# Sixteen weight sums of the out-projection formed by DMA in HBM in channel tiles 1 to 5

## The edit

The signs of two products are turned so that four of the five weight combinations are sums (products 0, 1, 4 and 6) and one a difference (product 3); the signs come back in the accumulation. The sixteen blocks of those four sums (four products of four blocks, 8 MB) are written to HBM. GpSimd issues eight copies of 1 MB (512 rows of 2 KB, HBM to HBM) and eight DMAs that add the other quarter to them, at two places of each channel tile from 1 to 5. The steps of the four products then load one block each, and GpSimd's `weight_sum` stays for product 3 alone. GpSimd forms all eight operand sums of product 1; VectorE's `odd_sums` are gone.

```diff
-PRODUCTS = [((0, 0), ALU.add, (0, 1)), ((0, 1), ALU.subtract, (1, 1)), ((1, 1), None, None),
-            ((0, 0), ALU.add, (1, 1)), ((1, 0), ALU.add, (1, 1)), ((0, 0), None, None),
-            ((1, 0), ALU.subtract, (0, 0))]
+PRODUCTS = [((0, 0), ALU.add, (0, 1)), ((0, 1), ALU.add, (1, 1)), ((1, 1), None, None),
+            ((0, 0), ALU.subtract, (1, 1)), ((1, 0), ALU.add, (1, 1)), ((0, 0), None, None),
+            ((1, 0), ALU.add, (0, 0))]
...
+PRESUMMED = [p for p, (_, op, _) in enumerate(PRODUCTS) if op is ALU.add]
+SUM_PARTS = 2 * len(PRESUMMED)
...
-    if _op is not None:
+    if _op is ALU.subtract:
         BLOCKS.append((_s, 1, _b))
...
+    w_sums = nc.dram_tensor("w_sums", [len(PRESUMMED), KT * P, HT * P], F32, kind="Internal").ap()
...
+                if s // HT in PRESUMMED:
+                    e = s % HT
+                    src = w_sums_v[PRESUMMED.index(s // HT), :, :, e * P:(e + 1) * P]
+                else:
+                    e = m * HT + s % HT
+                    src = w_out_v[:, (1 - h) * KT:(2 - h) * KT, e * P:(e + 1) * P]
+                sp.dma_start(OUT_STAGE[i % N_STAGE], src).then_inc(wo_loaded[i % N_STAGE], 16)
...
+            sp.wait_ge(sums_added, 16 * SUM_PARTS)
             load_out(0)
...
+            def sum_part(j):
+
+                q, r = j // 2, j % 2 * (KT * P // 2)
+                first, _, second = PRODUCTS[PRESUMMED[q]]
+                rows = w_out.rearrange("d n e -> (d n) e")
+                of = [rows[(1 - h) * KT * P + r:(1 - h) * KT * P + r + KT * P // 2, m * HT * P:(m + 1) * HT * P]
+                      for m, h in (first, second)]
+                return w_sums[q, r:r + KT * P // 2], of
+
+            def presum(j):
+
+                if j > 0:
+                    pool.wait_ge(sums_copied, 16 * min(j, SUM_PARTS))
+                if j < SUM_PARTS:
+                    total, of = sum_part(j)
+                    pool.dma_start(total, of[0]).then_inc(sums_copied, 16)
+                if j >= 2:
+                    total, of = sum_part(j - 2)
+                    pool.dma_start(total, of[1], accum_op=ALU.add).then_inc(sums_added, 16)
...
                     lo_of(0, c, W_GR, WSLOT["gr"])
+                    if not last:
+                        presum(2 * c - 2)
                     add_one(c + 1)
...
                     gate_low(c)
+                    if not last:
+                        presum(2 * c - 1)
                     y_part(c - 1)
...
                 i, op = FIRST_BLOCK[s], PRODUCTS[s // HT][1]
-                if op is not None:
+                if op is ALU.subtract:
                     for b in (i, i + 1):
...
                 if p == 1:
-                    if k % 2 == 1:
-                        return
                     if k == 0:
...
                 i = FIRST_BLOCK[s]
-                if PRODUCTS[s // HT][1] is None:
+                if PRODUCTS[s // HT][1] is not ALU.subtract:
                     act.wait_ge(wo_loaded[i % N_STAGE], 16 * (i // N_STAGE + 1))
...
-            def odd_sums(ks):
-                for k in ks:
-                    TT(b_of(1, k), y_r(k, 0), y_r(k, 1), ALU.add).then_inc(b_sum_v, 1)
-
-            odd_sums((1, 3))
             next_operand_low(-1)
...
-                if s == 0:
-                    odd_sums((5, 7))
```

More of the change, by code:

```diff
@@ L180, in weight_sums @@
 def weight_sums(s):
-    return sum(PRODUCTS[u // HT][1] is not None for u in range(s + 1))
+    return sum(PRODUCTS[u // HT][1] is ALU.subtract for u in range(s + 1))
 def copies(s):
@@ L195, in b_sums @@
 def b_sums(p):
-    return sum(KT // 2 if q == 1 else KT for q in range(p) if q in (1, 2, 3, 5, 6))
+    return KT * sum(q in SUMMED for q in range(p))
 SUMMED = (1, 2, 3, 5, 6)
@@ L467, in build @@
         wo_loaded = [sem(f"wo_loaded{i}") for i in range(N_STAGE)]
+        sums_copied = sem("sums_copied")
+        sums_added = sem("sums_added")
         wo_added = sem("wo_added")
         b_sum = sem("b_sum")
-        b_sum_v = sem("b_sum_v")
         b_high = sem("b_high")
@@ L494, in build @@
         w_out_v = w_out.rearrange("d (h k p) e -> p (d h k) e", h=2, p=P)
+        w_sums_v = w_sums.rearrange("q (k p) e -> q p k e", p=P)
         xp_v = x_prompt.rearrange("b t d -> (b t) d")
@@ L641, in load_out @@
                         sp.wait_ge(late_los, LATE_OUT + u + 1)
-                e = m * HT + s % HT
-                sp.dma_start(OUT_STAGE[i % N_STAGE], w_out_v[:, (1 - h) * KT:(2 - h) * KT, e * P:(e + 1) * P])\
-                    .then_inc(wo_loaded[i % N_STAGE], 16)
+                if s // HT in PRESUMMED:
[5 more added lines that the diff above has]
+                sp.dma_start(OUT_STAGE[i % N_STAGE], src).then_inc(wo_loaded[i % N_STAGE], 16)
             def load_silu(h):
@@ L886, in operand_sum @@
                 elif p == 2:
[L887 to L890, removed]
+                    pool.wait_ge(b_sum, k + 1)
                     TT(b_of(2, k), y_r(k, 0), y_cv(k, 0), ALU.subtract).then_inc(b_sum, 1)
@@ L1744, in operand_high @@
                 if p == 1:
-                    act.wait_ge((b_sum, b_sum_v)[k % 2], k // 2 + 1)
+                    act.wait_ge(b_sum, k + 1)
                 elif p in (2, 3, 5, 6):
@@ L1799, in _ @@
                 elif p == 3:
-                    A(two(c_half(HT + ei, 1)), got, ACT.Copy).then_inc(c_copied, 1)
+                    A(two(c_half(HT + ei, 1)), got, ACT.Copy, scale=-1.0).then_inc(c_copied, 1)
                 if s >= FINAL:
@@ L2158, in add_product @@
                     dve.wait_ge(c_added, additions(s - HT))
-                    TT(two(c_half(ei, 0)), two(c_half(ei, 0)), got, ALU.add).then_inc(c_added, 1)
+                    TT(two(c_half(ei, 0)), two(c_half(ei, 0)), got, ALU.subtract if p == 2 else ALU.add)\
+                        .then_inc(c_added, 1)
                 elif p == 4:
@@ L2166, in add_product @@
                     TT(two(c_half(ei, 1)), two(c_half(ei, 1)), got, ALU.add).then_inc(c_added, 1)
-                    TT(two(c_half(lower, 1)), two(c_half(lower, 1)), got, ALU.add).then_inc(c_added, 1)
+                    TT(two(c_half(lower, 1)), two(c_half(lower, 1)), got, ALU.subtract).then_inc(c_added, 1)
                 elif p == 6:
@@ L2205, in _ @@
             out_low(1)
-            dve.wait_ge(yr_in[0], 16)
-            dve.wait_ge(yc, KT)
-            dve.wait_ge(st_out, 16 * 6)
-            def odd_sums(ks):
-                for k in ks:
-                    TT(b_of(1, k), y_r(k, 0), y_r(k, 1), ALU.add).then_inc(b_sum_v, 1)
-            odd_sums((1, 3))
             next_operand_low(-1)
```

## What the kernel has to compute

```python
xn = rms_norm(x, pre_g)
u = jnp.einsum('btd,de->bte', xn, w_in)                    # 1024 -> 5120
xr, gr, cv_v, cv_g, gc = jnp.split(u, [D_RG, 2 * D_RG, 2 * D_RG + D_CV, 2 * D_RG + 2 * D_CV], axis=-1)
...
y_r = hr * jax.nn.silu(gr)
...
y_c = (jnp.einsum('btc,ce->bte', v, cv_w2) + cv_b2) * jax.nn.silu(gc)
y = jnp.einsum('btm,md->btd', jnp.concatenate([y_r, y_c], axis=-1), w_out)   # 2048 -> 1024
return x + rms_norm(y, post_g), ...
```

## The kernel as it stood

| | |
|---|---|
| median of 3 runs | 800.86 us (800.84 to 801.07) |
| the profiled execution: time, span | 801.16 us, 799.4 us |
| TensorE matmul busy | 782.3 us (98%) |
| VectorE busy | 670.5 us (84%) |
| ScalarE busy | 422.0 us (53%) |
| GpSimd busy | 385.4 us (48%) |
| mean granted TensorE clock | 0.995 of full speed |
| DMA, mean over the span | 103 GB/s |

### Its profile

One profiled execution on the slowest core, in us unless ns is written; L12 is line 12 of the kernel. 1 busy time (PEld: TensorE's weight loads), 2 busy tenths in 40 slices (PEclk: granted clock), 3 DMA queues, 4 the chain that ended last, 5 costly groups with the idle time before them and its releaser, 6 DMA issues. The chain is left out here.

```text
span 799.4 us, 12801 instructions
## 1 busy us (share of the span) xinstructions
PE 782.3 (98%) x5206; PEld 766.0 (96%) x5206; DVE 670.5 (84%) x566; ACT 422.0 (53%) x663; POOL 385.4 (48%) x216
## 2 busy tenths in 40 slices
PE   8999999999999999999999999999999899999996
PEld 6999999999999999999999989999998899999995
DVE  6789999999998968968977988982529999799794
ACT  6621365366366356356447579943514334566652
POOL 5423436437527526636636834010137895489220
PEclk9999999999999999999999999999999999999998
DMA  8311210311220220220220210413388553554684
GB/s 281 88 54 53 85 49 27 107 53 38 84 63 26 84 76 26 80 79 26 81 79 26 80 55 26 162 55 107 84 269 251 158 159 106 158 158 135 187 258 147
DMA packets 111404, 82.37 MB, mean 103 GB/s; under 512 B 3179, under 2 KB 101483, under 8 KB 111362
## 3 DMA queue, kind: packets, MB, share of 16 engines
q1 hardware_dynamic: 110432, 80.68, 32.9%
q0 software_dynamic: 928, 1.12, 0.5%
q10 hardware_dynamic: 2, 0.00, 0.0%
HBM read 68.55 MB, written 13.25 MB: 102 GB/s over the span
## 5 line engine op out<-in xcount | busy, mean ns | idle before, releaser
L924 PE MATMUL ps<-act_hi,w_hi 128*128 128x352 f32 (+5 forms) x1392 | 445.9, 320 | 4.7 <-DVE w_lo L2136 4.4
L926 PE MATMUL ps<-act_hi,w_lo 128*128 128x352 f32 (+5 forms) x1392 | 439.9, 316 | 0.0
L925 PE MATMUL ps<-act_lo,w_hi 128*128 128x352 f32 (+4 forms) x1328 | 421.5, 317 | 0.0
L1940 DVE SCALAR_TENSOR_TENSOR ps<-cv_in,par_cv,ps 128x1086 f32<-128x1086 f32 x232 | 313.8, 1353 | 7.8
L924 PEld LDWEIGHTS ps<-act_hi,w_hi 128*128 128x128 f32 x1392 | 262.0, 188 | 10.4 <-DVE w_lo L2136 4.8
L926 PEld LDWEIGHTS ps<-act_hi,w_lo 128*128 128x128 f32 x1392 | 262.5, 189 | 0.0
L925 PEld LDWEIGHTS ps<-act_lo,w_hi 128*128 128x128 f32 x1328 | 249.7, 188 | 0.2
L726 POOL TENSOR_TENSOR w_lo<-wstage,w_hi 128x1024 fp32r<-128x1024 f32 x40 | 97.3, 2441 | 69.6 <-ACT w_hi L1311 69.5
L925 PE MATMUL ps<-act_hi,w_hi 128*128 128x264 f32 (+2 forms) x256 | 73.5, 287 | 0.0
L1311 ACT ACTIVATE w_hi<-wstage 128x1024 fp32r<-128x1024 f32 x46 | 47.6, 1051 | 24.0 <-PE ps L926 17.6
L924 PE MATMUL ps<-act_lo,w_hi 128*128 128x264 f32 x192 | 55.6, 289 | 0.5 <-DVE w_lo L2136 0.5
(11 more groups left out here) (246 smaller groups left out, 1055.3 us busy)
## 6 DMA issues: line engine op xcount, KB each, us to landing
wstage<-in_w_in SPq DMA_DIRECT2D x40, 512.0 KB, 3.8
wstage<-in_w_out SPq DMA_DIRECT2D x20, 512.0 KB, 5.1
w_stage<-in_w_out SPq DMA_DIRECT2D x19, 512.0 KB, 4.5
stage<-in_w_out SPq DMA_DIRECT2D x9, 512.0 KB, 4.1
silu_spill<-silu_gc SPq DMA_DIRECT2D x8, 528.0 KB, 2.7
yr_spill<-y_rg SPq DMA_DIRECT2D x8, 528.0 KB, 2.7
silu_l<-silu_spill SPq DMA_DIRECT2D x8, 528.0 KB, 3.7
yr<-yr_spill SPq DMA_DIRECT2D x2, 2112.0 KB, 11.4
```

Source lines behind the costliest of these rows:

```text
L924: pe.matmul(out, wh, xh, start=start, stop=False)
L925: pe.matmul(out, wh, xl, start=False, stop=False)
L926: return pe.matmul(out, wl, xh, start=False, stop=stop)
L1940: STT(out=acc, in0=src, scalar=w, in1=acc, op0=ALU.mult, op1=ALU.add).then_inc(taps, 1)
```

## Forecast, written ahead of the run

The prediction took TensorE to bound the kernel, in the tiles and the out-projection. From 800.9 us it took off 4.0 for the third step's pause and 1.7 for the lowered clock: 795.2 us, range 793.0 to 799.5.

## On the chip

The edit saved 1.0% of the run time.

| | before | after |
|---|---|---|
| median, runs side by side | 801.07 us (800.84 to 802.08, 5 runs) | 793.17 us (792.78 to 793.51, 5 runs) |
| span of the profiled execution | 799.4 us | 791.0 us |
| TensorE matmul busy | 782.3 us (98%) | 779.7 us (99%) |
| VectorE busy | 670.5 us (84%) | 642.4 us (81%) |
| GpSimd busy | 385.4 us (48%) | 360.2 us (46%) |

The ratio is 0.990, with an interval of 0.9886 to 0.9913: 7.9 us faster. The kernel moves more bytes than before and ends earlier.

A forecast was written before the change was run, and what follows sets the result against it.

The forecast's parts named there:

- The pause at the third step: Out-projection, third step: the 3.97 us without a matmul, released by the low part of its weights, would go.
- 1.7 us of lowered clock: TensorE's time lost in the 7 us after the third step's pause, at granted clock 0.76; expected to go too.
- Two causes, both of which had to go: Third step's late low part: GpSimd's weight sum until 614.2 us, and VectorE's two odd operand sums, 4.66 us, ahead of it.
- Later fewer loads and sums bring little more: Later in the out-projection TensorE is nearly full, so fewer loads and sums gain little; no size given.
- The cost of the DMAs in the tiles: Sixteen 1 MB DMAs from GpSimd's queue; two issues, 0.7 us per strided load, should fit idle times of 5.9 and 5.7 us.
- The way to the other side: Issue pairs with copy waits take 7 us, delaying weight low parts 1.3 us at ten places: 808 us; chance of slower 0.09.
- The loads: Later in the out-projection, fewer loads would bring little more because TensorE is nearly full; no size given.

## Review

### Why the prediction was right, and one term too small

The main cause: TensorE waited for the low parts of weight blocks, and these were late because GpSimd added weight blocks, which kept the blocks back or held VectorE up, and because VectorE had operand sums ahead of them. With the pairs of blocks still loaded, VectorE's odd operand sums on GpSimd and only the additions of weights left out, the kernel took 793.53 us; with the additions it took 803.52. With the change, which has them done by DMAs long before, it took 793.17 against 801.07.

**The pause at the third step: right in size.** The prediction was that the 3.97 us without a matmul go, and with them 1.7 us of lowered clock. The lead of the new kernel at the end of that step is 5.62 us.

**Two causes, both of which had to go: right, but one was named at the wrong place.** The square of the two parts shows that both count: both as before 801.6 us, the weight sums taken off GpSimd but the odd operand sums kept on VectorE 799.15, the odd operand sums moved but the weight sums kept 803.52, both changed 793.17. Each half by itself leaves the third and the fourth step waiting, in one case behind VectorE's queue (pauses of 1.66 and 2.70 us at the third and fourth step), in the other behind GpSimd's (2.03 and 1.80 us). Moving the operand sums alone is a loss, as GpSimd then comes later to the weight sums and the granted clock falls twice instead of once.

The prediction took GpSimd's addition for the third step itself, which ended at 614.2 us, for one of the causes. In the kernel before, ScalarE had rounded that block by 615.25 us, and VectorE, at work without a break, came to its low part only at 618.16; so the step did not wait for that sum. The additions told there by holding VectorE up, as shown below: the second odd operand sum ended at 614.73, 0.6 us behind the third step's addition, and the low part took 3.35 us beside the next addition, that for the fourth step (617.64 to 620.44 us). With the operand sums moved alone, the third step's own addition did come last, and VectorE stood idle for 4.73 us until ScalarE had rounded the sum.

**"Later fewer loads and sums bring little more": the term that was mis-sized.** The sum had nothing for it, and it is 2.76 us, a third of the gain (the lead grows from 5.62 us at the end of the third step to 7.07 at the end of the eighth and 8.38 at the end of the nineteenth). The kernel before had three short pauses there, which the prediction does not list:

```profile
629.44 0.39 PE L924 MATMUL ps<-act_hi,w_hi 128*128 128x264 f32 x1 [0.39 <-DVE w_lo L2136]
...
653.79 0.39 PE L924 MATMUL ps<-act_lo,w_hi 128*128 128x264 f32 x1 [0.52 <-DVE w_lo L2136]
...
726.89 0.66 PE L1216 MATMUL ps<-ident,c_out 128*128 128x128 f32 x4 [0.67 <-ACT c_out L1807]
```

They are 1.6 us of idle time, but each also costs a restart: in the kernel with only the first product's sums formed in HBM, steps with a pause shown as 0.53 us take 0.78 us longer than those without, 0.25 more than the pause. Three of these bring the 1.6 us to 2.3; the last 0.4 us are not accounted for. The third pause, at a transpose, comes from the same adds through VectorE: a low part begun at 717.57 beside an addition took 3.28 us, and the sums of products that ScalarE's copies wait for stood behind it. With only the sums of the first product formed in HBM, waits of that kind come to 1.2 us, with all sixteen formed there, or with the additions left out, to 0.2.

How an addition on GpSimd slows VectorE is to be read from the kernel before. GpSimd's rows first, then VectorE's low part beside the second of them (that beside the first is in the earlier trace rows):

```profile
617.64 2.80 POOL L871 TENSOR_TENSOR wstage<-wstage,w_stage 128x1024 f32<-128x1024 f32 x1
...
625.44 2.86 POOL L871 TENSOR_TENSOR w_stage<-w_stage,stage 128x1024 f32<-128x1024 f32 x1 [1.21 <-DMA stage<-in_w_out]
```

```profile
625.96 3.43 DVE L2136 TENSOR_TENSOR w_lo<-wstage,w_hi 128x1024 fp32r<-128x1024 f32 x1
```

VectorE's low part of a weight block takes 1.2 us at its shortest. Begun 0.5 us behind an addition of GpSimd's, it ended at 629.39, which is 1.09 us after the addition's end at 628.30; the third step's, begun at 618.16, ended at 621.51, 1.07 us after the addition's end at 620.44. So VectorE waited for the other engine's instruction to end and then did its work, and this holds throughout: of the 168 low parts of the out-projections of the six traces, 98 began while an instruction of GpSimd's ran, and each of these ended 1.08 to 1.19 us after that instruction; the other 70 took 1.21 to 1.23 us. Of the pause of 3.97 us, 3.35 - 1.2, or about 2 us (an estimate), is VectorE's instruction standing behind GpSimd's. The Trainium skill, in "SBUF — State Buffer", section "SBUF: two separate sides", says that VectorE and GpSimd share one pair of ports as an exclusive lock, held for a whole instruction, also where VectorE has two inputs in SBUF and GpSimd's instruction reads SBUF. These rows agree with it.

**The cost of the DMAs in the tiles: right at nothing.** The issue of a copy took 0.65 to 0.70 us, as a strided load had before, that of an adding DMA 1.03 to 1.11, and a pair fitted into idle time of over 5 us. The first weight block of the out-projection is rounded at 595.59 us, against 595.54 before. The way to the other side, that GpSimd would be held up by its waits for the copies, did not come: a copy lands 6.8 us after its issue, and the next wait for it comes tens of microseconds later (97.8 and 131.7 us were the first two issues).

**The loads: right.** That fewer loads would not matter was argued from TensorE's being full; with all 48 loads kept and the additions left out the time was 793.53 us.

### What to carry to other kernels

Before moving work off an engine, list everything that the waiting consumer needs, and change all that is late: here two queues were late by about the same time, and freeing either alone gave 2.4 us or lost 2. A short pause of the busiest engine costs more than its idle time (restart, and at times the clock), so the sum of small waits further on belongs in the estimate. Sums of weights can be formed by adding DMAs in a stage where the queues are little used, at the price of issuing them. Look also for what an engine's work does to its neighbour: here VectorE's low part stood still while GpSimd's instruction ran.

### What the runs showed of the hardware that was not expected

The granted clock of TensorE fell not only after the pause of 3.97 us. It fell after one of 2.70 us with the odd sums kept on VectorE (mean 0.76 over the next 7 us, so at 1.2 GHz for part of them and at 2.4 for the rest), and after ones of 2.03 and 1.80 us with the odd sums moved alone; it stayed at 1.00 after pauses of 1.66 us (odd sums kept on VectorE) and 1.63 us (only the first product's sums formed in HBM). In each case where it fell, the cost was about 1.7 us of TensorE's time, behind the longer pauses and the shorter ones alike (estimated from the mean clock of the stretches).

The time of one and the same operation of VectorE, the low part of a block of 128x1024, lay between 1.21 and 3.46 us, the long ones all begun while an instruction of GpSimd's ran; how long is set by how much of that was left. With the odd sums moved alone it took 1.22 us at 618.67 although GpSimd was at its operand sums: the one in hand ended 0.08 us later.

An adding DMA of 1 MB from HBM to HBM took 12.9 us to land against 6.8 for a copy, and 1.09 us against 0.70 to issue (medians of eight). Six of the eight were issued right behind a copy and took 12.2 to 13.6 us; the two issued alone took 9.7 and 9.8.
